# Late conditioning vectors with the conditioning as the stationary operand in four column tiles

### What does this kernel compute?

```python
def _layer(x, c, ...):
    ada = (jax.nn.silu(c) @ w_ada + b_ada)[:, None, :]              # (B, 1, 6D)
    shift1, scale1, gate1, shift2, scale2, gate2 = jnp.split(ada, N_ADA, axis=-1)

    # token-mixing sub-layer
    h = rmsnorm(x, g_pre1) * (1.0 + scale1) + shift1
    z = h @ w_in                                                      # (B, T, IN_WIDTH)
    u_pool, u_lru, g_pool, g_lru = jnp.split(
        z, [POOL_WIDTH, POOL_WIDTH + LRU_WIDTH, POOL_WIDTH + LRU_WIDTH + D_MODEL], axis=-1)
    y_pool, new_pool = pool_mix(pool_buf, u_pool, start, w_pool_grp, pool_scale)
    xc, new_lru_buf = causal_dwconv(lru_buf, u_lru, w_lru_conv, b_lru_conv)
    y_lru, new_h = rglru(lru_h, xc, w_rg, b_rg, w_ig, b_ig, lru_lambda)
    merged = jax.nn.sigmoid(g_pool) * (y_pool @ w_pool_up) + jax.nn.sigmoid(g_lru) * (y_lru @ w_lru_up)
    x = x + gate1 * rmsnorm(merged @ w_out, g_post1)

    # channel-mixing sub-layer (gated ConvFFN)
    h = rmsnorm(x, g_pre2) * (1.0 + scale2) + shift2
    up = h @ w_ffn_up                                                 # (B, T, 2*D_FF)
    upc, new_ffn_buf = causal_dwconv(ffn_buf, up, w_ffn_conv, b_ffn_conv)
    gt, val = jnp.split(upc, 2, axis=-1)
    f = jax.nn.gelu(gt, approximate=True) * val
    x = x + gate2 * rmsnorm(f @ w_ffn_down, g_post2)
    return x, new_pool, new_lru_buf, new_h, new_ffn_buf
```

### What does the change do?

For the late vectors the operands of the matmul are exchanged. The silu of the conditioning (128 rows of one k-chunk, 17 columns) is the stationary operand, loaded at column 0, 32, 64 or 96 of the array, and 512 columns of weights move through it; so one slot of weights is 8 matmuls (2 k-chunks times 4 column tiles) in place of 32. The weights are packed anew on the host for this: a slot holds 2 of the 16 k-chunks for all 2048 values of a vector, and the eight steps of a vector accumulate in one PSUM bank. When the eighth is done, VectorE transposes the bank (128x512, in 32x32 blocks) into the SBUF area of the vectors, and one or two operations over 272 values per partition add the bias and apply the gain, in place of two to four operations of 17 values in each step. The halo matmuls take the bank that no vector is using. Two further edits lie in the same diff: the convolution's loop has its tap outside and its channel half inside, and in the M units of role 1 the carried state is the scan's initial value, where two small operations put it in before. The remainder of the diff, not shown, is bookkeeping of signals and the waits' new keys.

```diff
--- before.py
+++ after.py
@@ -365,11 +367,28 @@
         self.ada(0, i, 7)
 
     def ada_step(self, n=1):
+
+        c = self.c
         for _ in range(n):
             if self.ada_todo:
                 m, i = self.ada_todo.pop(0)
-                self.flip ^= 1
-                self.ada(m, i, 6 + self.flip)
+                bank = 6 + m % 2
+                w = self.weights(("ada", m, i))
+                if i == 0:
+                    self.claim(bank, 1)
+                wide = w.rearrange("p a b -> p (a b)").rearrange("p (k j c) -> p k j c", k=2, j=4)
+                self.wait_ge(c.pzero, bank)
+                ins = None
+                for k in (2 * i, 2 * i + 1):
+                    for j in range(4):
+                        ins = self.e.matmul(self.hw.psf[32 * j:32 * j + 17, bank * 512:bank * 512 + 512],
+                                            lhsT=self.hw.sl[:, k, :], rhs=wide[:, k % 2, j], start=k == 0,
+                                            stop=k == DK - 1, tile_position=(0, 32 * j))
+                ins.then_inc(c.ada.sem, c.ada.count((m, i)))
+                c.freed["ada", m, i] = (c.ada, (m, i))
+                if i == 7:
+                    self.lend(bank, 1, (c.tr, m))
+                self.idle_bank = 13 - bank if i < 7 else bank
 
     def wait_h(self, ph, k):
         self.wait_ge(self.c.hx, (ph, k))
...
@@ -483,7 +502,8 @@
         c, g = self.c, self.g
         w = self.weights(("pz", gr))
         for j in range(2):
-            b, hb = self.ring(), 6 + j
+            b, hb = self.ring(), self.idle_bank
+            c.halo_bank[gr, j] = hb
             self.claim(b, 3)
             for k in range(DK):
                 ins = self.mm(b, w[:, k, j * 128:(j + 1) * 128], self.hm[:, k], spans(g.n), k == 0, k == DK - 1)
...
@@ -946,7 +966,7 @@
         for j in range(2):
             u = self.pool_u(gr, j)
             us = u[:, pr:g.pu].rearrange("p (s t) -> p s t", s=SEQS)
-            b, hb = 3 * j, 6 + j
+            b, hb = 3 * j, c.halo_bank.get((gr, j), 6)
             self.wait_pool_u(gr)
             if g.role:
                 self.wait_ge(c.ph, (gr, j))
...
@@ -1053,7 +1073,7 @@
         m = 2 if st == "o" else 5
         dst = c.f32v({("o", "A"): g.o_oa, ("o", "B"): g.o_ob}.get((st, hf), g.o_d), 16, g.sb)
         self.square_psum(st, hf, ch, b, n, 0.5 if st == "o" else None)
-        self.wait_ge(c.md, (m, 7, 1))
+        self.wait_ge(c.md, m)
         if st == "o":
             self.wait_ge(c.mrg, (7, 1))
         elif hf == "A":
...
@@ -1240,15 +1259,36 @@
             n = 2 * i + j
             self.ts(c.ev, (m, i, j), hw.mod[:, m, n, :], c.ps(bank, 17, j * 17), 0.5, c.cv(CV_BADA + 16 * m + n),
                     ALU.mult, ALU.add)
-        for j in range(2):
-            n = 2 * i + j
-            out = hw.mod[:, m, n, :]
-            self.wait_ge(c.ev, (m, i, j))
-            if m in (1, 4):
-                self.ts(c.md, (m, i, j), out, out, 1.0, c.cv((CV_GPRE1 if m == 1 else CV_GPRE2) + n), ALU.add, ALU.mult)
-            elif m in (2, 5):
-                self.ts(c.md, (m, i, j), out, out, c.cv((CV_GPOST1 if m == 2 else CV_GPOST2) + n),
-                        0.5 if m == 2 else 1.0, ALU.mult, ALU.mult)
+        if m == 1:
+            for j in range(2):
+                out = hw.mod[:, m, 2 * i + j, :]
+                self.wait_ge(c.ev, (m, i, j))
+                self.ts(c.md, (m, i, j), out, out, 1.0, c.cv(CV_GPRE1 + 2 * i + j), ALU.add, ALU.mult)
+
+    def ada_vector(self, m):
+
+        c, hw = self.c, self.hw
+        out = hw.mod[:, m]
+        per = lambda col: hw.cvec[:, col:col + 16].unsqueeze(2).broadcast_to([128, 16, 17])
+        self.wait_ge(c.ada, (m, 7))
+        flat = hw.mod[:].rearrange("p m k j -> p (m k j)")
+        o = {2: 3, 3: 4, 4: 0, 5: 0}[m] * 272
+        rows = flat[:, o:o + 512]
+        if m > 3:
+            self.wait_store("pool_p")
+            if self.g.role:
+                self.wait_ge(c.ph, (0, 1))
+        if m == 5:
+            self.wait_ge(c.ev, 4)
+        self.e.transpose(out=rows, in_=c.ps(6 + m % 2, 512)).then_inc(c.tr.sem, c.tr.count(m))
+        self.wait_ge(c.tr, m)
+        self.stt(c.ev, m, out, rows.rearrange("p (k j) -> p k j", k=16)[:, :, 0:17], 0.5, per(CV_BADA + 16 * m),
+                 ALU.mult, ALU.add)
+        if m != 3:
+            self.wait_ge(c.ev, m)
+            gain = {2: CV_GPOST1, 4: CV_GPRE2, 5: CV_GPOST2}[m]
+            self.stt(c.md, m, out, out, {2: 0.5, 4: 1.0, 5: 1.0}[m], per(gain), ALU.add if m == 4 else ALU.mult,
+                     ALU.mult)
 
     def ada_pair(self, i):
         self.ada(1, i, 6)
...
@@ -1258,8 +1298,8 @@
         for _ in range(n):
             if self.ada_todo:
                 m, i = self.ada_todo.pop(0)
-                self.flip ^= 1
-                self.ada(m, i, 6 + self.flip)
+                if i == 7:
+                    self.ada_vector(m)
 
     def normed(self, name, k0, k1):
         c, n = self.c, self.g.n if name == "m" else NP
...
@@ -1288,6 +1328,8 @@
         cT = hw.rstd[:, 0:272].rearrange("p (k j) -> p k j", k=DK)
         th = hw.rstd[:, 272:544].rearrange("p (k j) -> p k j", k=DK)
         self.e.memset(hw.ones[:], 1.0).then_inc(c.ones.sem, c.ones.count(0))
+        for b in (6, 7):
+            self.zero(c.pzero, b, c.ps(b, 512))
         self.wait_ge(c.th, 0)
         self.stt(c.sl, 0, hw.sl[:], th, 1.0, cT, ALU.add, ALU.mult)
         self.wait_ge(c.ld["cvec"], 0)
...
@@ -1370,9 +1412,9 @@
         self.wait_ge(c.uz, u)
         if ph == "M":
             self.wait_ge(c.us, (u, 1))
-        for j in range(2):
-            self.wait_ge(c.c0, (u, j))
-            for k in range(3):
+        for k in range(3):
+            for j in range(2):
+                self.wait_ge(c.c0, (u, j))
                 wk = c.cv(CV_WLC + 16 * k + ch + j)
                 if k:
                     self.wait_ge(c.cv_, (u, j, k - 1, "p"))
...
@@ -1415,12 +1457,6 @@
         self.tt(c.tuu, u, gv[:, :, 0:n], gv[:, :, 0:n], xc[:, :, 0:n], ALU.mult)
         self.wait_ge(c.tuu, u)
         if ph == "M":
-            if g.role:
-                f1 = hw.fix[:, :, 0:1]
-                self.tt(c.fx, (u, 0), f1, av[:, :, 0:1], hw.h_carry[:, ch:ch + 2].unsqueeze(2), ALU.mult)
-                self.wait_ge(c.fx, (u, 0))
-                self.tt(c.fx, (u, 1), gv[:, :, 0:1], gv[:, :, 0:1], f1, ALU.add)
-                self.wait_ge(c.fx, (u, 1))
             as_ = av[:, :, npr:n].rearrange("p c (s t) -> p c s t", s=SEQS)[:, :, :, 0]
             gs_ = gv[:, :, npr:n].rearrange("p c (s t) -> p c s t", s=SEQS)[:, :, :, 0]
             self.wait_ge(c.ld["sth"], 0)
...
@@ -1430,7 +1466,8 @@
             self.zero(c.fx, (u, 4), as_)
             self.wait_ge(c.fx, (u, 4))
         for j in range(2):
-            self.e.tensor_tensor_scan(out=gv[:, j, 0:n], data0=av[:, j, 0:n], data1=gv[:, j, 0:n], initial=0.0,
+            h0 = hw.h_carry[:, ch + j:ch + j + 1] if ph == "M" and g.role else 0.0
+            self.e.tensor_tensor_scan(out=gv[:, j, 0:n], data0=av[:, j, 0:n], data1=gv[:, j, 0:n], initial=h0,
                                       op0=ALU.mult, op1=ALU.add).then_inc(c.scan.sem, c.scan.count((u, j)))
         self.wait_ge(c.scan, (u, 1))
         self.copy(c.hc, u, hw.h_carry[:, ch:ch + 2].unsqueeze(2), gv[:, :, npr - 1:npr])
...
@@ -2065,8 +2102,11 @@
 
     rg = A(w_rg)[0].reshape(8, 2, 128, 256).transpose(0, 2, 1, 3)
     ig = A(w_ig)[0].reshape(8, 2, 128, 256).transpose(0, 2, 1, 3)
+    ada = tiles(w_ada)
+    wide = np.asarray(w_ada, f32)[0].reshape(8, 2, 128, 6, 16, 4, 32)[:, :, :, 2:]
+    ada[0, 16:] = wide.transpose(3, 0, 2, 1, 5, 4, 6).reshape(32, 128, 16, 256)
     weights = {
-        "w_ada": tiles(w_ada), "w_in": tiles(w_in),
+        "w_ada": ada, "w_in": tiles(w_in),
         "w_pool_grp": np.ascontiguousarray(A(w_pool_grp)[0].reshape(4, 2, 128, 256).transpose(2, 0, 1, 3)),
         "w_rgig": np.ascontiguousarray(np.stack([rg, ig], axis=2)),
         "w_pool_up": tiles(w_pool_up, 8), "w_lru_up": tiles(w_lru_up), "w_out": tiles(w_out),
...
```

More of the change, by code:

```diff
@@ L129, with __init__ @@
 class Signal:
-    def __init__(self, sem, table, unit=1):
-        self.sem, self.table, self.unit, self.n = sem, table, unit, 0
+    def __init__(self, sem, table, unit, known):
+        self.sem, self.table, self.unit, self.known, self.n = sem, table, unit, known, 0
     def count(self, key):
@@ L141, in at @@
     def at(self, key):
-        return self.table.get(key, 1)
+        return self.table[key] if self.known else self.table.get(key, 1)
 PE_SIGNALS = ("sums", "ada", "z", "gate", "pz", "ph", "grp", "mg", "op", "fu", "fd")
@@ L147 @@
                "st15", "hp", "hs", "yp", "mt", "tab", "gp", "nsq", "h2", "fuu", "fc0", "gelu")
-DVE_SIGNALS = ("ones", "sl", "dv", "ev", "md", "nx", "hs1", "hs2", "uz", "us", "cv_", "xcb", "hl", "so", "tgx", "tuu",
+DVE_SIGNALS = ("ones", "pzero", "tr", "sl", "dv", "ev", "md", "nx", "hs1", "hs2", "uz", "us", "cv_", "xcb", "hl", "so", "tgx", "tuu",
```

(12 more changed lines are left out.)

### Where does the old version spend its time?

How to read it: one execution, slowest core, us unless ns; L and a number is a source line. 1 busy time by engine, 2 the same in 40 slices (tenths; PEclk the granted TensorE clock), 3 DMA queues, 4 the chain that set the end, 5 groups by cost and what they waited for, 6 DMA issues and landing times.

```text
span 2289.7 us, 37595 instructions; the slowest of 8 cores (2283.0 to 2289.7 us)
## 1 busy us (share of the span) xinstructions
PE 2086.0 (91%) x14624; PEld 1024.2 (45%) x14624; DVE 1031.1 (45%) x2122; ACT 894.1 (39%) x1248; POOL 146.5 (6%) x281
## 2 busy tenths in 40 slices
PE   1348999999899999999889999999999999999995
PEld 0123444444455555555445555555554444444442
DVE  0335999997511111111246656642000777764003
ACT  1446888997210000012364454442112444443111
POOL 0000000000000000000000000000000000000000
PEclk9558999999999999999999999999999999999997
DMA  7996566557366666569899877778777999989993
GB/s 176 248 204 123 86 112 117 114 94 147 74 106 107 111 114 116 103 102 179 175 204 193 175 146 139 127 141 177 132 131 120 181 196 194 191 159 170 193 194 102
DMA packets 64743, 336.05 MB, mean 147 GB/s; under 512 B 7216, under 2 KB 7728, under 8 KB 32048
## 3 DMA queue, kind: packets, MB, share of 16 engines
q0 software_dynamic: 39888, 273.17, 68.2%
q1 hardware_dynamic: 24672, 60.40, 8.3%
HBM read 585.58 MB, written 21.12 MB: 265 GB/s over the span
## 4 chain that ended last, share of the span: by engine, by line
PE 79%; DVE 7%; issue 5%; DMA 4%; ACT 3%; another core or an unknown queue 1%; SPq 0%; DVEq 0%; ACTq 0%; POOLq 0%
PE ps_all L324 78%; DVE sb_R L1211 3%; ACT sb_R L708 3%; DMA sb_R<-xp 2%; DVE sb_R L1214 2%; DVE sb_R L1433 1%; DMA sb_R<-xm 1%; PE ps_all L357 1%; DMA sb_w<-w_ada 0%; DMA sb_w<-w_in 0%; SPq L1874 0%; DVE sb_mod L1219 0%; DVEq L280 0%; ACT sb_rstd L708 0%
## 5 line engine op out<-in xcount | busy, mean ns | idle before, releaser
L324 PE MATMUL ps_all<-sb_R,sb_w 128*128 128x512 bf16 (+2 forms) x12288 | 1919.9, 318 | 6.8 <-ACT sb_R L708 3.6
L324 PEld LDWEIGHTS ps_all<-sb_R,sb_w 128*128 128x128 bf16 x12288 | 926.6, 98 | 980.9 <-issue 22.4
L708 ACT ACTIVATE sb_R<-ps_all 128x128 f32<-128x128 f32 (+6 forms) x384 | 197.4, 549 | 586.8 <-PE ps_all L324 541.0
L1214 DVE SCALAR_TENSOR_TENSOR sb_R<-sb_R,sb_cvec 128x384 f32<-128x384 f32 (+3 forms) x576 | 369.8, 688 | 29.5 <-ACT sb_R L708 18.3
L708 ACT ACTIVATE sb_R<-sb_R 128x579 f32<-128x579 f32 (+8 forms) x216 | 202.9, 959 | 96.0 <-DMA sb_R<-xp 52.0
L1211 DVE TENSOR_TENSOR sb_R<-sb_R 128x579 bf16<-128x579 f32 (+9 forms) x148 | 160.4, 1084 | 148.4 <-ACT sb_R L708 117.2
L708 ACT ACTIVATE sb_wsm<-ps_all 128x579 bf16<-128x579 f32 (+1 forms) x64 | 39.9, 623 | 393.4 <-PE ps_all L324 393.4
L708 ACT ACTIVATE sb_R<-ps_all,sb_cvec 128x579 f32<-128x579 f32 (+4 forms) x184 | 165.5, 901 | 36.0 <-PE ps_all L324 22.2
L324 PE MATMUL ps_all<-sb_R,sb_ones 128*128 128x512 bf16 (+1 forms) x144 | 45.2, 436 | 116.2 <-ACT sb_R L708 116.2
L1211 DVE TENSOR_TENSOR sb_R<-sb_R,sb_mod 128x128 f32<-128x128 f32 x96 | 27.0, 290 | 247.7 <-ACT sb_R L1067 240.8
L1211 DVE TENSOR_TENSOR sb_R<-sb_R,sb_rstd 128x579 f32<-128x579 f32 (+5 forms) x128 | 116.3, 934 | 14.1 <-ACT sb_rstd L708 12.9
(11 more groups left out here) (50 smaller groups left out, 717.8 us busy)
## 6 DMA issues: line engine op xcount, KB each, us to landing
sb_w<-w_ffn_up POOLq DMA_DIRECT2D x96, 1024.0 KB, 10.8
sb_w<-w_ada POOLq DMA_DIRECT2D x48, 1024.0 KB, 13.3
sb_w<-w_ffn_down POOLq DMA_DIRECT2D x48, 1024.0 KB, 11.1
sb_w<-w_in POOLq DMA_DIRECT2D x36, 1024.0 KB, 10.4
sb_w<-w_out POOLq DMA_DIRECT2D x16, 1024.0 KB, 9.8
sb_R<-xm SPq DMA_DIRECT2D x4, 2182.0 KB, 59.8
sb_R<-xp SPq DMA_DIRECT2D x4, 2170.0 KB, 54.3
sb_w<-w_lru_up POOLq DMA_DIRECT2D x8, 1024.0 KB, 13.8
```

The source lines that it names most:

```text
L324: ins = self.e.matmul(self.c.ps(b, c1 - c0, c0 - groups[0][0]), lhsT=lhsT, rhs=rhs[:, c0:c1], start=first, stop=last)
L708: self.e.activation(out=out, in_=in_, func=func, **kw).then_inc(signal.sem, signal.count(key))
L1214: self.e.scalar_tensor_tensor(out=out, in0=in0, scalar=scalar, in1=in1, op0=op0, op1=op1).then_inc(signal.sem, signal.count(key))
```

### How fast was the old version?

| | |
|---|---|
| time, median of 3 runs (lowest, highest) | 2292.88 us (2290.28, 2619.59) |
| profiled execution, its own time | 2291.23 us |
| its span on the slowest core (core 3, role 1) | 2289.7 us |
| spans of the eight cores | 2283.0 to 2289.7 us |
| core 3: PE, DVE, ACT busy | 2086.0, 1031.1, 894.1 us |
| core 3, 345 to 540 us (its M units): PE, DVE, ACT busy of 195 us | 181.3, 186.1, 171.8 us |
| core 4 (role 0), span 2286.8 us, 150 to 760 us: PE, DVE busy of 610 us | 583.7, 285.6 us |
| core 3: L357 (steps of `ada`), all 48 | 1536 matmuls and 1536 weight loads |
| granted TensorE clock, mean over the span, core 3 and core 4 | 0.964, 0.965 |

### What was predicted before the run?

TensorE was taken to bound nearly all of the kernel. From 2292.9 us, 3 us (distance of the cores without a prefix below the slowest) and 8 us (32 shorter late steps) came off, giving 2282 us, range 2266 to 2304.

### What happened to the run time?

About level: a run takes 0.29% less time than it did.

| | before | after |
|---|---|---|
| time, median (lowest, highest), 12 runs each on one chip | 2291.72 us (2289.38, 2619.59) | 2285.61 us (2282.37, 2691.61) |
| ratio after to before, 95% interval | | 0.9971 (0.9963 to 0.9979) |
| profiled execution, its own time | 2291.23 us | 2283.87 us |
| its span on the slowest core (core 3 in both) | 2289.7 us | 2282.3 us |
| core 3: PE, DVE, ACT busy | 2086.0, 1031.1, 894.1 us | 2081.0, 1013.9, 895.4 us |

In the highest times one die ran at a lower granted clock (for the kernel after, means of 0.80 to 0.89 on its cores where the others have 0.96 to 0.98); the ratios, the averages over cores and the medians given with a number of runs in brackets leave such runs out. A second comparison on one chip gave 0.9964 (0.9951 to 0.9978). So the kernel is faster by 0.3%, about 6.6 us: small, but clear of noise.

The account below looks back on a forecast made before the run.

Parts of the forecast that it names:

- Side by side, not one after another: Late step on TensorE: the four column tiles run at the same time, 0.44 us a step in place of 1.75 us.
- the case that the tiles run one after another: Late steps on TensorE: each takes 1.75 us, 0.94 us more, 30 us over 32 steps; kernel 2320 us.
- 0.55 us a step, so 0.26 us saved: Late step on TensorE: 0.81 us falls to 0.55 us, with something lost at changes between whole array and column tiles.
- Times 32 on every core: Late steps on TensorE: 0.26 us saved in each of 32 steps, 8 us on every core.
- perhaps 2: Recurrent stage, cores without a prompt prefix: TensorE nearly full, no carry, so perhaps 2 us gained beyond the 8 us.
- 1.1 to 1.4 us a unit of VectorE, about 10 us: Eight M units, cores with a prefix: VectorE saves evictions 0.55 us, carry 0.54 us, some tenths by convolution order.
- The other cores stand 3 us below the slowest and end last: Cores without a prefix: 3 us below the slowest before, gaining less in the recurrent stage, so they end last afterwards.

### Why the prediction held, and where its sum was off

The prediction was 2282 us against 2292.9, a gain of 11 us, with a range of 2266 to 2304. Measured are 2285.6 us against 2291.7, medians of all 12 runs each, a gain of 6 to 7 us (6.6 us by the ratio). Direction and range held, but the range was wide enough to hold no change at all (2291.7 us lies in it), so that it says little. The sum was 3 us for a distance between two kinds of cores and 8 us for the shorter steps. Both terms were too large, and a third, which didn't enter the sum, was twice what came.

**The main cause.** What moves the time is the exchange of operands: with it alone, the carry and the convolution as before, the kernel took 2283.5 us (9 runs) where the full change took 2282.9 us (8 runs) and the kernel before 2290.1 us (13 runs) on the same chip, a ratio of 0.9974 (0.9962 to 0.9986) to before; with the carry and the convolution alone changed the ratio was 0.9995 (0.9985 to 1.0006). The exchange works in three places. Where TensorE is never idle, the shorter step gives 0.16 us per step: the periods in the merge fell from 23.01 and 30.41 us to 22.85 and 30.25 us. In the second half of the recurrent units of the cores with a prefix (the M units, where VectorE was busy for 186.1 of 195 us) it is VectorE, relieved of an eviction of 0.56 us per unit (the gap behind the scans fell from 1.20 to 0.64 us); running each step's matmuls twice changed nothing there. In the units of the cores without a prefix, the sum of six periods went from 143.6 or 144.5 us to 140.6 us: 1.6 us by the shorter steps, the rest as long waits for ScalarE went, by the trace because VectorE has fewer evictions there too.

**"Side by side, not one after another."** This held. Four matmuls in four column tiles start within 10 ns, and the next four 0.22 us later. With all eight matmuls of a step in one tile each step took 1.28 us more and the kernel 2316.35 us, near the 2320 us named for the case that the tiles run one after another.

**"0.55 us a step, so 0.26 us saved."** The estimate for the new step was met from step to next work (0.54 us), and yet a step saves only 0.16 us. The estimate compared start to start on one side alone. The change from the whole array to column tiles costs 0.10 us on the way in as well, and this falls ahead of the step: the main matmuls between two steps span 29.60 us before and 29.70 us after. So a step costs 0.43 us of streaming and 0.2 us of changing over, in place of 0.81 us.

**"Times 32 on every core."** In the P units of the cores with a prefix (first half of their units) the period was 20.89 us before and after: TensorE waits for ScalarE right behind the first gate matmuls, and what the step gives up the wait takes. It stays 20.89 us even with the step's matmuls twice; with all in one column tile, 1.28 us more, it rose to 21.6 us. Some seven steps there were free before and are free after. That leaves 17 steps in the merge, about 2.7 us on these cores at 0.16 us each. On the other cores the 18 merge steps give about 2.9 us by the same count, and a little more where two stand together, since a pair pays the changeover once (0.54 us for a pair). In their units, with a pair in each of six periods, 3.0 to 3.9 us went. Only 0.26 us a period of this, 1.6 us in all, is the shorter pair (23.48 to 23.22 us); the rest of its 0.54 us was taken back by a longer wait for ScalarE (0.36 to 0.63 us). The other 1.5 to 2.3 us came from long periods: three or four of the six had been 24.2 to 24.6 us long, and one is now (24.44 us). There TensorE had waited about 1.1 us for ScalarE and ScalarE 1.35 us for a product of VectorE, which had eight small late operations (1.24 us) in its stream. Now VectorE has none in most of these units, and the one long period that is left comes right behind the eviction of a whole vector (1.73 us). With each step's matmuls run twice, a pair took longer than before the change, and still no period was long, so it isn't the shorter step that took these waits away, and the trace points at the relief of VectorE; no run took the evictions away by themselves. For these cores the prediction allowed "perhaps 2" us beyond the 8 us, and left them out of the sum.

**"1.1 to 1.4 us a unit of VectorE, about 10 us."** For the cores with a prefix, beyond their steps. This was the largest error of a single term, though the sum didn't use it. The parts were read rightly, 0.56 us for the evictions and 0.52 us for the carry, but the convolution's new order gave nothing that shows (8.45 and 8.46 us for its twelve operations). And the relief doesn't all arrive: three of the eight periods (five on core 3) were at 21.04 to 21.28 us already, and none of these periods fell below 21.04 us in any run. The eight periods went from 176.3 us to 170.8 to 172.1 us in sum, a mean of 22.04 us to 21.4 or 21.5 us: 4.3 to 5.5 us, not 10.

**"The other cores stand 3 us below the slowest and end last."** This gave the first 3 us of the sum, and it has the largest part in the miss. The 3 us are the distance of cores 0 and 4 in one profile (2286.8 of 2289.7 us); in that same profile core 2, also without a prefix, stood at 2288.9 us. On average over 13 runs of the kernel before, the slowest core without a prefix stood 1.5 us below the slowest of all (2287.8 and 2289.3 us), and the averages of the two kinds were equal (2286.0 us without, 2285.8 us with one). Afterwards they didn't end last alone. Their average went to 2279.7 us and that of the cores with a prefix to 2278.4 us, and in the eight runs of the changed kernel on that chip the slowest core was four times of the first kind, three times of the second and once one of each. So on that chip the sum, in averages, reads: 1.5 us in place of 3, 6.5 us for the slowest core without a prefix (2287.8 to 2281.3 us) in place of 8, and 0.6 us lost because the slowest of all eight stood above it (2281.9 us): 7.4 us in place of 11. The 6.5 us came near the 8 us by some luck: the steps alone gave less, and the long waits that went, which the sum did not have, made up for part of it.

### What carries over to other kernels?

Measure a small insertion into an engine's stream as a period, from one to the next, and not from its own start: a changeover ahead of it is charged to its neighbour, and a wait behind it can take back what it gives. If matmuls have few moving columns (17 here, 25 ns each, 32 to a slot) and their data can be packed anew on the host, the exchange with column tiles pays when the groups of four (0.22 us each) and the two changeovers (0.1 us each) take less than the short matmuls did, here 0.43 + 0.2 us against 0.81 us; doing two steps back to back pays the changeover once (0.54 us saved for a pair against 0.16 us for a single step). An operation taken off a second engine is worth, per iteration, at most the distance to the next bound, here 21.04 us a unit. And when a forecast hangs on which core ends last, take the distance between kinds of cores from many runs, not from one profile.

### What did the runs show of the hardware?

The change between the whole array and four column tiles cost 0.10 us into the tiles and 0.11 us out of them, and it was paid once a step, with 8 matmuls in between or with 16. At the change into the tiles the next weight load started 0.12 us behind the start of the last main matmul, a short one, where before the change it started 2 ns behind it. Whether the 0.1 us is the array running empty or this load (0.09 us) no longer hiding was not told apart. The late eviction was cheaper than thought: transposing a whole bank, and the operations over 272 values behind it, by the tile view of the kernel after (core 3, min/median/max in ns):

```profile
L1233 DVE SCALAR_TENSOR_TENSOR sb_mod<-sb_mod,sb_cvec x7: 442/442/443, 383.2 to 1022.5; 128x272 f32<-128x272 f32 x7
L1283 DVE STREAM_TRANSPOSE sb_mod<-ps_all x4: 707/710/717, 382.4 to 1021.2; 128x512 f32<-128x512 f32 x4
```

So a vector costs VectorE 0.71 us and one or two times 0.44 us, at most 1.6 us, where the prediction allowed 2 to 3 us. The scan with a carried initial value per partition took 4.88 us for its two instructions, 4.75 us with the constant 0, so that 0.13 us of the 0.52 us of the carry came back in it.
